# A conditioned decoder trunk on eight cores: partial sums of squares on VectorE, the first norm beside the first products, and the last store in four parts

**Profiler page.** How to read it: one execution, slowest core, us unless ns; L and a number is a source line. 1 busy time by engine, 2 the same in 40 slices (tenths; PEclk the granted TensorE clock), 3 DMA queues, 4 the chain that set the end, 5 groups by cost and what they waited for, 6 DMA issues and landing times.

```text
span 3125.5 us, 52488 instructions; the slowest of 8 cores (3119.4 to 3125.5 us)
## 1 busy us (share of the span) xinstructions
PE 2939.1 (94%) x18979; PEld 1543.6 (49%) x19120; DVE 1375.6 (44%) x2545; ACT 1147.3 (37%) x2057; POOL 231.5 (7%) x435
## 2 busy tenths in 40 slices
PE   3989999899999899999999999999999999999997
PEld 1555665556655466645655444444444344444443
DVE  2566414754145743176423464136422564146422
ACT  3455304443035632155322463135412463144411
POOL 1020100100000101010000010001000010010000
PEclk9999999999999999999999999999999999999999
DMA  9565874368623277543327734344444234434341
GB/s 191 90 104 94 143 129 75 61 108 142 123 43 67 49 132 132 94 82 55 82 41 149 156 62 85 72 84 78 78 75 74 43 61 86 80 74 88 68 81 54
DMA packets 53354, 280.27 MB, mean 90 GB/s; under 512 B 7888, under 2 KB 14464, under 8 KB 23920
## 3 DMA queue, kind: packets, MB, share of 16 engines
q0 software_dynamic: 36944, 250.56, 45.6%
q1 hardware_dynamic: 16160, 26.34, 3.1%
HBM read 506.72 MB, written 13.24 MB: 166 GB/s over the span
## 4 chain that ended last, share of the span: by engine, by line
PE 83%; DVE 6%; issue 4%; ACT 4%; DMA 2%; POOL 1%; DVEq 0%; ACTq 0%; POOLq 0%; SPq 0%
PE ps L417 75%; PE ps L375 2%; PE ps L471 2%; PE ps L448 1%; DVE tmpn L955 1%; DMA ring<-w_ada 1%; ACT h L699 1%; PE ps L400 1%; DVE x L984 1%; DVE acc L1077 1%; POOL acc L1395 1%; ACT sq L667 0%; DVE tmpn L1256 0%; DVE x L1304 0%; PE ps L594 0%
## 5 line engine op out<-in xcount | busy, mean ns | idle before, releaser
L417 PE MATMUL ps<-h,ring 128*128 128x384 bf16 (+1 forms) x7295 | 1390.3, 349 | 30.1 <-DVE aext L1106 13.0
L417 PEld LDWEIGHTS ps<-h,ring 128*128 128x128 bf16 x7360 | 714.6, 98 | 661.0 <-issue 54.2
L417 PE MATMUL ps<-fbuf,wide 128*128 128x384 bf16 (+1 forms) x5076 | 963.8, 347 | 2.4
L417 PEld LDWEIGHTS ps<-fbuf,wide 128*128 128x128 bf16 x5120 | 499.3, 98 | 441.5 <-issue 1.9
L1277 DVE TENSOR_TENSOR fbuf<-tmpw 128x384 bf16<-128x384 f32 (+1 forms) x640 | 395.7, 622 | 507.5 <-ACT tmpw L873 507.5
L667 ACT ACTIVATE sq<-x 128x384 bf16<-128x384 f32 (+1 forms) x344 | 190.5, 561 | 981.8 <-DVE x L984 949.7
L873 ACT ACTIVATE tmpw<-ps 128x384 f32<-128x384 f32 (+1 forms) x640 | 338.7, 532 | 556.9 <-PE ps L417 554.5
L984 DVE SCALAR_TENSOR_TENSOR x<-ps,modsP,x 128x256 f32<-128x256 f32 (+2 forms) x320 | 203.0, 641 | 678.4 <-PE ps L417 678.4
L699 ACT ACTIVATE h<-tmpn,modsP 128x512 bf16<-128x512 f32 (+2 forms) x320 | 191.2, 634 | 54.5 <-DVE tmpn L955 52.8
L955 DVE SCALAR_TENSOR_TENSOR tmpn<-x,modsP,rs 128x384 f32<-128x384 f32 (+2 forms) x304 | 180.6, 634 | 67.2 <-ACT rs L675 50.2
L375 PE MATMUL ps<-sq,onesM 128*128 128x384 bf16 (+1 forms) x342 | 122.1, 361 | 62.3 <-ACT sq L667 62.0
(11 more groups left out here) (128 smaller groups left out, 1550.0 us busy)
## 6 DMA issues: line engine op xcount, KB each, us to landing
ring<-w_ff POOLq DMA_DIRECT2D x64, 1024.0 KB, 10.3
wide<-w_ff POOLq DMA_DIRECT2D x64, 1024.0 KB, 10.0
ring<-w_ada POOLq DMA_DIRECT2D x48, 1024.0 KB, 10.7
ring<-w_even POOLq DMA_DIRECT2D x28, 1024.0 KB, 11.7
ring<-w_odd POOLq DMA_DIRECT2D x24, 1024.0 KB, 9.7
x<-x_b POOLq DMA_DIRECT2D x3, 1536.0 KB, 38.4
y_b<-x SPq DMA_DIRECT2D x3, 1536.0 KB, 9.4
xahead<-x_b POOLq DMA_DIRECT2D x4, 1024.0 KB, 6.9
```

Source lines behind the costliest of these rows:

```text
L417: mm = pe.matmul(t[:, 0:n], wt[:, k, oc * 128:(oc + 1) * 128], src[:, k, o:o + n], start=(k == 0), stop=(k == nk - 1))
```

**Timings so far.**

| what | value |
|---|---|
| time, median of 3 runs | 3129.37 us (3128.93 to 3130.06) |
| profiled execution: its own time, and its span on the slowest core | 3127.05 us, 3125.5 us |
| spans of the eight cores | 3119.4 to 3125.5 us |
| TensorE matmul busy | 2939.1 us (94%) |
| VectorE busy | 1375.6 us (44%) |
| ScalarE busy | 1147.3 us (37%) |
| GpSimd busy | 231.5 us (7%) |
| chain that ended last | TensorE 83%, VectorE 6%, ScalarE 4%, issue 4%, DMA 2% |
| granted TensorE clock, mean of the core | 0.99 |

**Computes.**

```python
def rmsnorm(x, g):
    xf = x.astype(jnp.float32)
    y = xf * lax.rsqrt(jnp.mean(xf * xf, axis=-1, keepdims=True) + EPS)
    return (y * g.astype(jnp.float32)).astype(x.dtype)

def modulate(x, shift, scale):
    return x * (1 + scale[:, None, :]) + shift[:, None, :]

# trunk(...)
    c_act = jax.nn.silu(c)
    for l in range(DEPTH):
        mod = (c_act @ w_ada[l] + b_ada[l]).reshape(n, N_MOD, D_MODEL)
        sh1, sc1, g1, sh2, sc2, g2 = (mod[:, i] for i in range(N_MOD))
        h = modulate(rmsnorm(x, norm_g[l, 0]), sh1, sc1)
        y = ...                                   # even_mixer or odd_mixer of h
        x = x + g1[:, None, :] * y
        h = modulate(rmsnorm(x, norm_g[l, 1]), sh2, sc2)
        x = x + g2[:, None, :] * (jnp.square(jax.nn.relu(h @ w_ff1[l])) @ w_ff2[l])
    x = rmsnorm(x, final_g)
```

**Patch.** There are three parts.

First, for the norms behind the MLPs (`ni` even and above 0) ScalarE squares chunk 0 into a float32 buffer (`tmpw`), VectorE adds the squares of chunks 1 to 4 to it in place, and writes the sum with chunk 5 into chunk 5's bf16 buffer. TensorE then has three matmuls for the sum (chunks 5, 6, 7) in place of eight.

Second, the first norm goes segment by segment. The sum of segment 0 stands ahead of the modulation products, that of segment 1 behind them, and that of segment 2 among the first layer's products of segment 1; its scale and shift come behind those. The second segment of `x` is loaded ahead of the fifth weight tile. In the other even layers the reciprocal root of the last segment is taken ahead of the first sigmoid and not behind it.

Third, the final output of the last segment of block 1 is stored in four transfers of two chunks each.

```diff
+def added(b, ni, s, k):
+    return isinstance(ni, int) and ni > 0 and ni % 2 == 0 and 0 < k < 5
+def late(j):
+    return {1: (0, 1, 2), 2: (3, 4, 5), 3: (6, 7)}.get(j, ())
+def stores(b, s):
+    return (2, 4, 6, 8) if (b, s) == (NBLK - 1, LAST[-1]) else (8,)
...
         def stat_mm(b, ni, s, k):
             o, n = span(b, s)
+            k0 = 5 if ni > 0 and ni % 2 == 0 else 0
+            if k0 and k == 0:
+                return
             slot = next_sq()
-            if k == 0:
+            if k < k0:
+                return
+            if k == k0:
...
-            pe.wait_ge(*at("sq", b, ni, s, k))
-            pe.matmul(ps.tiles[NRING + s][:, 0:n], onesM[:, :], slot[:, 0:n], start=(k == 0), stop=(k == KC - 1)).then_inc(
+            pe.wait_ge(*at("sqsum", b, ni, s) if k0 and k == k0 else at("sq", b, ni, s, k))
+            pe.matmul(ps.tiles[NRING + s][:, 0:n], onesM[:, :], slot[:, 0:n], start=(k == k0), stop=(k == KC - 1)).then_inc(
...
# TensorE, even
                         gemm(b, wt, 2 * jj, s, ("av", b, l, s, j), h, hni=2 * l if j == 0 else None)
+                        if first and s == 1:
+                            for k in late(j - 1):
+                                stat_mm(0, 0, 2, k)
                         gemm(b, wt, 2 * jj + 1, s, ("ag", b, l, s, j), h)
-                        if s == 0 and j == 0:
+                        if first and (s, j) == (1, 3):
+                            for k in late(j):
+                                stat_mm(0, 0, 2, k)
+                        if s == 0 and j == 0 and not first:
                             stat_mm(*((b, 2 * l, LAST[b]) if (b, l) != (1, 0) else (0, 2 * DEPTH, LAST[0])), KC - 1)
...
# TensorE, start
+        for k in range(KC):
+            stat_mm(0, 0, 0, k)
         for g in range(4):
             ada(0, g)
-        for s in segs(0):
-            for k in range(KC):
-                if (s, k) != (LAST[0], KC - 1):
-                    stat_mm(0, 0, s, k)
+        for k in range(KC):
+            stat_mm(0, 0, 1, k)
...
# ScalarE
         def square(b, ni, s, k):
             o, n = span(b, s)
-            slot = next_sq(b, ni, s, k)
+            if ni > 0 and ni % 2 == 0 and k == 0:
+                act.wait_ge(*at("f", b, ni // 2 - 1, 31, LAST[b]))
+                slot = tmpw[s]
+            else:
+                slot = next_sq(b, ni, s, k)
...
# ScalarE, even
+            first = b == 0 and l == 0
+            if not first:
+                rsqrt(*((b, 2 * l, LAST[b]) if (b, l) != (1, 0) else (0, 2 * DEPTH, LAST[0])))
...
-                    if (b, l) == (1, 0):
-                        if s == 0 and j == 0:
-                            rsqrt(0, 2 * DEPTH, LAST[0])
-                        continue
-                    if s == 0 and j == 0:
-                        rsqrt(b, 2 * l, LAST[b])
-                        shift(b, 2 * l, LAST[b], 0, 4)
-                    if s == 0 and j == 1:
-                        shift(b, 2 * l, LAST[b], 4, KC)
+                    if first:
+                        if s == 1:
+                            if j == 1:
+                                act.wait_ge(*at("xfirst2", 0))
+                            for k in late(j):
+                                square(0, 0, 2, k)
+                        if (s, j) == (1, 3):
+                            rsqrt(0, 0, 2)
+                            shift(0, 0, 2, 0, KC)
+                    elif (b, l) != (1, 0) and s == 0 and j < 2:
+                        shift(b, 2 * l, LAST[b], 4 * j, 4 * j + 4)
...
# ScalarE, start
-        for s in segs(0):
+        for s in range(LAST[0]):
             act.wait_ge(*at("xfirst%d" % s, 0))
             for k in range(KC):
                 square(0, 0, s, k)
-            if s < LAST[0]:
-                rsqrt(0, 0, s)
-                shift(0, 0, s, 0, KC)
+            rsqrt(0, 0, s)
+            shift(0, 0, s, 0, KC)
...
# VectorE
+        def add_squares(b, ni, s, k):
+            o, n = span(b, s)
+            slot = sqs[0 if known is None else known[("buffer", b, ni, s, k)]]
+            dve.wait_ge(*at("sq", b, ni, s, k))
+            if k > 1:
+                dve.wait_ge(*at("sqadd", b, ni, s, k - 1))
+            if k < 5:
+                dve.tensor_tensor(out=tmpw[s][:, 0:n], in0=tmpw[s][:, 0:n], in1=slot[:, 0:n], op=ALU.add).then_inc(
+                    *inc("sqadd", b, ni, s, k))
+            else:
+                dve.tensor_tensor(out=slot[:, 0:n], in0=tmpw[s][:, 0:n], in1=slot[:, 0:n], op=ALU.add).then_inc(
+                    *inc("sqsum", b, ni, s))
...
# VectorE, even
-                    if s == 0 and j < 2 and (b, l) != (1, 0):
+                    if s == 0 and j < 2 and (b, l) != (1, 0) and not first:
                         scale(b, 2 * l, LAST[b], 4 * j, 4 * j + 4)
+                    if first and (s, j) == (1, 3):
+                        scale(0, 0, 2, 0, KC)
...
# VectorE, ffn
                 residual(b, l, 2 * l + 2, 5, s, g, ("f2", b, l, s, g))
+                if 0 < g < 6:
+                    add_squares(b, 2 * l + 2, s, g)
...
# VectorE, final
-            op.then_inc(*inc("yx", b, s))
+                if k + 1 in stores(b, s):
+                    op.then_inc(*inc("yx", b, s, k + 1))
...
# GpSimd, start
         load_x(0)
-        for i in range(5):
+        for i in range(4):
             load(i)
         load_x(1)
+        load(4)
...
# SyncE
-                sp.wait_ge(*at("yx", b, s))
-                sp.dma_start(out=y_out[b][:, :, o:o + n], in_=x[:, :, o:o + n]).then_inc(*inc("ydone%d" % s, b, by=16))
+                done = 0
+                for k in stores(b, s):
+                    sp.wait_ge(*at("yx", b, s, k))
+                    sp.dma_start(out=y_out[b][:, done:k, o:o + n], in_=x[:, done:k, o:o + n]).then_inc(
+                        *inc("ydone%d" % s, b, by=16))
+                    done = k
```

More of the change, by code:

```diff
@@ L656, in next_sq @@
             sqn["n"] += 1
-            sqn["keys"].append(key)
+            sqn["keys"].append((("sqadd" if added(*key) else "sqfree"),) + key)
+            sig.value[("buffer",) + key] = i % NSQ
             if i >= NSQ:
-                act.wait_ge(*at("sqfree", *sqn["keys"][i - NSQ]))
+                act.wait_ge(*at(*sqn["keys"][i - NSQ]))
             return sqs[i % NSQ]
```

**Estimate beforehand.** The prediction took TensorE to bound the kernel in all three places. It summed 18.4 (matmuls) + 8 (start) + 4 (store) + 2 (reciprocal root) = 32 us, so 3097 us, range 3087 to 3109.

**After the run.** New time over old: 0.9913, so faster.

The changed kernel takes 3106.23 us, the median of 5 runs, beside 3129.94 us for the kernel before on the same chip. Some executions of both had a lower granted clock on one die or on both: they are left out of every comparison of times, and where the text speaks of cores at full clock, it means the dies of all executions whose mean granted clock stayed above 0.98. The ratio is 0.9913, 95% interval 0.9892 to 0.9934: about 27 us less (21 to 34). The profiled execution took 3106.23 us, its span on the slowest core is 3104.7 us, and the eight spans reach from 3093.7 to 3104.7 us (3119.4 to 3125.5 us before).

What follows compares the result with a forecast made beforehand.

Steps and rivals of the forecast that it cites:

- the new start: Start to the first layer's products: segment 0 summed early, products near 53 us instead of 67.94; 8 us gained.
- the split store: Kernel's end: storing pairs of chunks lets three quarters leave during the final multiplications; 4 us.
- an earlier reciprocal root: Other even layers: taking the reciprocal root earlier may give 2 us.
- The matmuls' term: Norms behind the MLPs: 60 sum matmuls of 384 columns and 40 of 512 dropped from TensorE; 18.4 us.
- the strongest way to a slower kernel: VectorE's in-order wait for squares delays residuals and PSUM release: 50 us back, 3147 us; chance of slower 0.02.
- the 10 us of the estimate: First layer: third segment's norm, from square to shift, follows the second segment's last products; 10 us of idle TensorE.
- The end near 100 us: First layer: products that ended at 107.95 us should end near 100; 8 us gained.

Runs made afterwards that it cites:

- the second part alone: Kernel before with only the segment-by-segment first norm, load order and earlier reciprocal root: one comparable execution, 3117.4 us, beside 3124.6 to 3128.8 us before.

**Why the prediction was right, and where its terms were off.**

The main cause is the 100 sum matmuls that TensorE no longer does behind the MLPs. The kernel went from 3129.9 to 3106.2 us in the medians, ratio 0.9913, about 27 us (21 to 34), where the prediction had 32 us and 3097 us. With the partial sums on VectorE as the only change, the kernel before was already 16 us faster (11 to 22), and the eight second MLP stages (four layers, two blocks) were together 19 us shorter. Of the prediction's other terms, 14 us for the new start, the split store and an earlier reciprocal root, the start and the store came out at 6.5 us and the third can't be told: the time fell into the stated range because the largest term held.

**The matmuls' term held.** The prediction priced each at what it takes from a stream without gaps, 18.4 us for 60 of 384 and 40 of 512 columns. In the trace of the changed kernel the eight stages are 18.7 us shorter, as means of eight cores, and in the last MLP a product group takes 6.90 us where with its sum matmul it took 7.12 us.

**The adds are free, as predicted.** It put them into VectorE's idle time and feared VectorE's wait for each square as the strongest way to a slower kernel. With all 100 adds and their waits gone (and the squares of five chunks left out of the sums), the changed kernel had a ratio of 0.9910, beside 0.9913 with them, and a product group took the same time, 6.91 us. VectorE merely waited 6.16 us for the next product group instead of 4.57 us.

**The start's term was too large: 8 us forecast, 3.8 us measured** as the mean of eight cores (4.8 us with the second part alone). Its own parts don't give 8: products 15 us earlier, less 10 us of idle TensorE for the third segment's norm, leave 5 us, and the prediction names nothing for the other 3. Both parts were about right. The products begin at 52.8 us on the slowest core, as forecast (near 53), 15 us earlier than before. The way from there to the end of the first layer's products grew from 40.0 to 51.5 us, by 11.5 us. Of this 8.6 us are the pause for the third segment's norm: 1.14 us in front of its last sums, 4.12 us up to the first shifted chunk, and 3.3 us in which products wait for chunk after chunk (six of them take from 87.63 to 91.92 us, 1.0 us at full clock). That is near the 10 us of the estimate. Another 2.7 us are the third segment's sum matmuls, paced by ScalarE's squares, which stood ahead of the products before and now stand among them; the prediction left them out. The end near 100 us could still have come if a stall of 4.0 us had gone, in which TensorE waits for a PSUM bank until ScalarE has reached its first sigmoids. It is still there, 3.92 us at 59.7 us, with ScalarE shifting the second segment first. That stall was read from the trace and not tried.

**The clock behind the pause costs less than the pause.** Between 84 and 102 us the granted clock was 0.62 to 0.72 of full speed in the changed kernel, a mix of the 2.4 and 1.2 GHz levels, after TensorE had stood idle for 4.12 us. With 36 extra matmuls in the pause it was 0.91 to 1.00. The Trainium skill says of this gate (TensorE: Matmul & The Clock Gate, Part 1) that "the default state is throttled, and activity releases the throttle"; the filled pause agrees. On the three cores that kept 1.00, the third segment's products took 13.9 us, beside 16.3 us as the mean of the changed kernel: about 2.4 us for the clock. It explains little of the 11.5 us by which the stretch grew, for the kernel before was not at full clock there either (0.89 from 83 us on, where its last 136 products took 24.9 us, and 22.0 us at 0.162 us each). So the pause itself, and not the clock after it, takes most of the 15 us back.

**The store gave 2.7 us, not 4.** From the last multiplication to the end of the span the eight cores took 7.9 us before and 5.1 us after, as means. With the four transfers as the only change it was 5.3 us, and the whole time moved by less than its interval (ratio 0.9983 to 1.0009). The prediction let three quarters of the segment leave during its multiplications. The DMA view of the last 18 us before and the last 14 us after, on the slowest core in 40 slices (busy tenths, then GB/s), shows why they could not:

```profile
DMA  0000079999999999940000001999999999999000
GB/s 0 0 0 0 0 264 400 378 373 378 400 378 387 391 387 382 378 164 0 0 0 0 0 0 59 391 378 382 391 382 378 382 400 369 382 410 341 14 0 0
```

```profile
DMA  0000059999999999999999999999999999999000
GB/s 0 0 0 0 0 199 380 386 380 380 369 380 369 363 380 386 398 392 410 357 386 392 392 374 380 392 386 363 375 410 357 380 375 392 374 392 328 6 0 0
```

Before, the DMA engines had a gap between the store of segment 0 and that of segment 1, while VectorE multiplied. After, the engines are still busy with segment 0 when the first quarter of segment 1 is ready, and the two stores follow each other without a gap at some 380 GB/s, 4.19 MB in 11 us. So the end hangs on the transfers, and by this reading a finer cut of segment 1 would leave it where it is; storing segment 0 in parts as well, whose eight multiplications are done before its store begins, was not tried. On the other cores the same bytes took up to 14.0 us. The Trainium skill (DMA: Bandwidth & Descriptors, Specifications) gives about 358 GB/s as a core's share of its memory; from first packet to last the eight cores stored at 299 to 376 GB/s, 352 as a mean, which agrees.

**The earlier reciprocal root, 2 us in the sum, stays open.** It spares ScalarE two loads of function tables, 1.28 us each, in each of the three even layers concerned. With the second part of the change alone these layers gained 3.9 us together, in the changed kernel they lost 0.2 us, in one profiled execution each; single cores differ by more than that between executions. That part alone was 9.5 us faster as a mean of the cores at full clock, about its start's 4.8 and these 3.9 us. The three parts alone gave 17.2, 9.5 and 2.4 us in that measure. Their sum, 29 us, and the 25 us of the stages' 18.7, the start's 3.8 and the end's 2.7 us both lie within the interval of the 27 us.

**What to carry to other kernels.**

Where TensorE runs without a gap, an instruction taken from its stream was worth the time to the next one's start (0.22 us here), not the length of its own record (0.38 us). Work moved to an engine that idled for most of each period was free here, where its result was needed a whole period later; a nearer deadline was not tried. Starting a stage earlier is worth only what doesn't come back as a pause inside it: list every wait of the new order, the old stalls included, and check that the list adds up to the gain that you forecast. Splitting a last store closed the gap ahead of it and no more; before counting on it, look at what is still queued ahead.

**What the runs showed of the hardware.**

A pause of 4.12 us in TensorE's stream left the granted clock at 0.62 to 0.72 over the 18 us around and behind it. The 64 products there, partly waiting for ScalarE, took 15.4 to 16.8 us, where 13.9 us were enough at 1.00: the half-speed clock cost 1.5 to 2.9 us. With the pause filled and without, the stretch from the last sums came out in steps over the cores, near 19.0, 20.3 and 21.5 us, and not as a spread. At the end the last 4.19 MB of a core took 11.1 to 14.0 us in one execution of the changed kernel, and up to 15.3 us with the pause filled. Every load of ScalarE's function tables took 1.28 us, and as a median the next activation started 0.01 us behind it.
